# A two-layer attention block on one core: the third branch's output product as three fp32r products, and the branches' sum on pairs of chunks

## The diff under test

Both layers are changed alike. On TensorE, branch c's output goes the way of the other two: its weights are split into high and low parts, its rows (`o["c"]`) into `oa_hi` and `oa_lo`, and `branch_out` makes three fp32r products for each slice. Two chunks share a bank and are reported together. On VectorE, `branch_in` works on pairs of chunks (128x512), `split_y` too; the places of `sub_norm` and of `lower` among them are new, and the low parts of w_out's first four half-tiles are formed during branch c. ScalarE forms the four high tiles of branch c's weights and the high part of its rows, and those of the sum on pairs.

```diff
@@ -502,7 +502,7 @@
         names = ["cq", "ckv"] + [name + "1" * j for name in ("za", "qb") for j in range(2)] + ["kvb"] + \
                 [name + "1" * j for name in ("zb", "qc", "kc", "vc", "zc") for j in range(2)]
         for key in [(name, l) for name in names] + [("gcols", l, i) for i in range(12)] + \
-                [("wo" + br, l, i) for br in "ab" for i in range(2)] + [("out", l, i) for i in range(4)]:
+                [("wo" + br, l, i) for br in "abc" for i in range(2)] + [("out", l, i) for i in range(4)]:
             first[key] = len(uppers)
             uppers += [(key, j) for j in range(2)]
     upper_used = {}
@@ -521,7 +521,7 @@
 
     def o_parts(br):
 
-        return (oa_hi, oa_lo) if br == "a" else (h_upper, h_lo[:, 0:4])
+        return (h_upper, h_lo[:, 0:4]) if br == "b" else (oa_hi, oa_lo)
 
     def h_hi(c, n=1):
         t = (h_upper, h_upper2)[c // 4]
@@ -889,33 +889,25 @@
                 if n > 1 and us[n - 2][3]:
                     values(us[n - 2])
 
-        wo_slot = {}
+        wo_bank = {}
 
         def branch_out(br, l, c):
-            if br != "c":
-                tile, j = ("wo" + br, l, c // 4), c // 2 % 2
-                n, col = first[tile] + j, slice(P * (c % 2), P * (c % 2) + P)
-                if c == 0:
-                    pe.wait_ge(o_split, when(o_split, br, l))
-                if c % 2 == 0:
-                    pe.wait_ge(lower_ready, when(lower_ready, n))
-                b = claim("gemm", ("wo" + br, l, c), y_ready, br, l, c)
-                hi, lo = upper_tile(n), upper_source(n)[1]
-                for k in range(4):
-                    m = product(b[:, 0:S], (hi[:, k, col], lo[:, k, col]), [o_[:, k] for o_ in o_parts(br)], k == 0, k == 3)
-                m.then_inc(psum_ready, wrote("wo" + br, l, c))
-                if c % 2:
-                    upper_used[n] = ticks.counts["psum_ready"]
-                if c % 4 == 3:
-                    release(*tile)
-                return
-            if c % 4 == 0:
-                wo_slot[br] = take("wo" + br, l, c // 4)
-            w = wo_slot[br]
-            chunk(("wo" + br, l, c), "gemm", y_ready, (br, l, c), 4,
-                  lambda k: w[:, k, P * (c % 4):P * (c % 4) + P], lambda k: o[br][:, k])
+            tile, j = ("wo" + br, l, c // 4), c // 2 % 2
+            n, col = first[tile] + j, slice(P * (c % 2), P * (c % 2) + P)
+            if c == 0:
+                pe.wait_ge(o_split, when(o_split, br, l))
+            if c % 2 == 0:
+                pe.wait_ge(lower_ready, when(lower_ready, n))
+                wo_bank[br] = claim("gemm", ("wo" + br, l, c // 2), y_ready, br, l, c // 2)
+            hi, lo = upper_tile(n), upper_source(n)[1]
+            for k in range(4):
+                m = product(wo_bank[br][:, S * (c % 2):S * (c % 2) + S], (hi[:, k, col], lo[:, k, col]),
+                            [o_[:, k] for o_ in o_parts(br)], k == 0, k == 3)
+            if c % 2:
+                m.then_inc(psum_ready, wrote("wo" + br, l, c // 2))
+                upper_used[n] = ticks.counts["psum_ready"]
             if c % 4 == 3:
-                release("wo" + br, l, c // 4)
+                release(*tile)
 
         def modulation(l, i):
 
@@ -1036,8 +1028,6 @@
                 branch_out("b", l, c)
                 if c in (3, 4):
                     spread(("sub", l), 4 * (c - 3), 4, dve_step, "sub", l, 2 * (c - 3) + 1)
-            for c in range(4):
-                pe.wait_ge(o_ready, when(o_ready, "c", l, c))
             for c in range(KD):
                 branch_out("c", l, c)
             rows_of = [(("out", l, c), yo_ready, (("out", l, c // 2), c % 2)) for c in range(KD)]
@@ -1674,7 +1664,9 @@
                 modulation(*SLOW_SUMS[l, n])
 
         def upper_rows(br, l):
-            act.wait_ge(o_ready, when(o_ready, "b", l, 7))
+            act.wait_ge(o_ready, when(o_ready, "c", l, 3) if br == "c" else when(o_ready, "b", l, 7))
+            if br == "c":
+                act.wait_ge(psum_ready, when(psum_ready, "woa", l, 3))
             nc.scalar.activation(o_parts(br)[0], o[br], ACT.Copy).then_inc(o_upper_ready, tick(o_upper_ready, br, l))
 
         for l in range(L):
@@ -1813,12 +1805,17 @@
                 form_upper(first["wob", l, 0] + n)
             if l == 0:
                 modulation(1, 1)
+            form_upper(first["woc", l, 0])
             token_root("sub", l, n=8)
-            for n in range(PIECES):
-                form_upper(first["out", l, 0] + n)
-            for c in range(KD):
-                act.wait_ge(y_ready, when(y_ready, "sum", l, c))
-                nc.scalar.activation(h_hi(c), gates[:, c], ACT.Copy).then_inc(h_upper_ready, tick(h_upper_ready, "y", l, c))
+            form_upper(first["woc", l, 0] + 1)
+            upper_rows("c", l)
+            for n in range(2, PIECES):
+                form_upper(first["woc", l, 0] + n)
+            for c in range(0, KD, 2):
+                act.wait_ge(y_ready, when(y_ready, "sum", l, c // 2))
+                nc.scalar.activation(h_hi(c, 2), gates[:, c:c + 2], ACT.Copy)\
+                    .then_inc(h_upper_ready, two(h_upper_ready, "y", l, c))
+                form_upper(first["out", l, 0] + c // 2)
             act.wait_ge(mod_ready, when(mod_ready, "gpost", l))
             for c in range(KD):
 
@@ -2377,10 +2374,11 @@
             m = V.tensor_tensor(h_lo[:, a], h[:, a], h_hi(c, n).bitcast(F32), ALU.subtract)
             m.then_inc(h_split, two(h_split, name, l, c) if n > 1 else tick(h_split, name, l, c))
 
-        def split_y(l, c):
-            dve.wait_ge(h_upper_ready, when(h_upper_ready, "y", l, c))
-            V.tensor_tensor(h_lo[:, c], gates[:, c], h_hi(c).bitcast(F32), ALU.subtract)\
-                .then_inc(h_split, tick(h_split, "y", l, c))
+        def split_y(l, n):
+            c, pair = 2 * n, slice(2 * n, 2 * n + 2)
+            dve.wait_ge(h_upper_ready, when(h_upper_ready, "y", l, c + 1))
+            V.tensor_tensor(h_lo[:, pair], gates[:, pair], h_hi(c, 2).bitcast(F32), ALU.subtract)\
+                .then_inc(h_split, two(h_split, "y", l, c))
 
         def gate_gain(l):
 
@@ -2509,16 +2507,19 @@
             if l == 1:
                 gate_gain(1)
 
-            def branch_in(br, c):
-                b = psum(dve, "wo" + br, l, c)
-                dst = gates[:, c] if br == "a" else tmp[:, c % 2]
-                V.scalar_tensor_tensor(dst, gates[:, KD * "abc".index(br) + c], 1.0, b[:, 0:S], ALU.add, ALU.mult)\
-                    .then_inc(y_ready, tick(y_ready, br, l, c))
+            def branch_in(br, n):
+                b = psum(dve, "wo" + br, l, n)
+                pair = slice(2 * n, 2 * n + 2)
+                at_ = KD * "abc".index(br) + 2 * n
+                part = (tmp, probsT[:, 0])[n % 2]
+                V.scalar_tensor_tensor(gates[:, pair] if br == "a" else part, gates[:, at_:at_ + 2], 1.0,
+                                       b.rearrange("p (a s) -> p a s", a=2), ALU.add, ALU.mult)\
+                    .then_inc(y_ready, tick(y_ready, br, l, n))
                 if br != "a":
-                    dve.wait_ge(y_ready, when(y_ready, br, l, c))
-                    m = V.tensor_tensor(gates[:, c], gates[:, c], tmp[:, c % 2], ALU.add)
+                    dve.wait_ge(y_ready, when(y_ready, br, l, n))
+                    m = V.tensor_tensor(gates[:, pair], gates[:, pair], part, ALU.add)
                     if br == "c":
-                        m.then_inc(y_ready, tick(y_ready, "sum", l, c))
+                        m.then_inc(y_ready, tick(y_ready, "sum", l, n))
 
             def sub_norm(c):
                 r = spread_root("sub", l, first=4 * (c // 2))[:, S * (c % 2):S * (c % 2) + S]
@@ -2529,29 +2530,37 @@
                 V.scalar_tensor_tensor(o["c"][:, c], o["c"][:, c], 0.5, z["c"][:, c], ALU.mult, ALU.mult)\
                     .then_inc(o_ready, tick(o_ready, "c", l, c))
 
-            for c in range(KD):
-                branch_in("a", c)
-                if c == 0:
+            for n in range(4):
+                branch_in("a", n)
+                if n == 0:
                     lower_rows("b", l)
-                if c > 1 and c % 2 == 0:
-                    lower((("wob", l, (c // 2 - 1) // 2), (c // 2 - 1) % 2))
+                if n > 0:
+                    lower((("wob", l, (n - 1) // 2), (n - 1) % 2))
             lower((("wob", l, 1), 1))
-            for c in range(KD):
-                branch_in("b", c)
-                if c == 1:
+            for n in range(4):
+                branch_in("b", n)
+                if n == 0:
                     inverse_tokens("sub", l, n=8)
-                if c in (3, 4):
-                    sub_norm(2 * c - 6)
-                    sub_norm(2 * c - 5)
-                if c > 4 and c % 2:
-                    lower((("out", l, 0), c // 2 - 2))
-            for c in range(KD):
-                branch_in("c", c)
-                if c > 0:
-                    split_y(l, c - 1)
```

(23 more changed lines are left out.)

## The program it belongs to

```python
for l in range(DEPTH):                       # DEPTH = 2
    ...
    o_a = (mla_branch(...) * silu(za)) @ w_o_mla[l]      # (256 x 512) @ (512 x 1024)
    o_b = (swa_branch(...) * silu(zb)) @ w_o_swa[l]
    o_c = (diff_branch(...) * silu(zc)) @ w_o_diff[l]    # diff_branch ends in an RMS norm per head (g_sub)
    g = sigmoid(gcols).reshape(B, S, N_BRANCH, D)
    y = (g[:, :, 0] * o_a + g[:, :, 1] * o_b + g[:, :, 2] * o_c) @ w_out[l]
    x = x + gate * rms_norm(y, g_post[l])
```

## The kernel as it stood

| what | value |
|---|---|
| median of 3 runs (lowest, highest) | 2136.7 us (2134.66, 2137.38) |
| the profiled execution: its time, its span | 2132.88 us, 2131.0 us |
| busy: TensorE (PE), weight loads (PEld) | 2088.6 us (98%), 1876.8 us (88%) |
| busy: VectorE (DVE), ScalarE (ACT) | 1638.0 us (77%), 1289.3 us (61%) |
| granted TensorE clock, mean | 0.988 |
| chain that ended last: PE, DVE, ACT, DMA | 92%, 4%, 2%, 2% |

### Its profile

The page is one execution under the profiler, slowest core; times in us unless marked ns, Lnnn a source line. Parts: engine busy times, 40 slices in busy tenths (PEclk is TensorE's granted clock), DMA queues, the critical chain, the costliest instruction groups (busy, mean ns, idle before and its releaser), DMA issues.

```text
span 2131.0 us, 33431 instructions
## 1 busy us (share of the span) xinstructions
PE 2088.6 (98%) x12878; PEld 1876.8 (88%) x12878; DVE 1638.0 (77%) x1957; ACT 1289.3 (61%) x1568; POOL 52.6 (2%) x38
## 2 busy tenths in 40 slices
PE   5999999999999999999999999999999999999998
PEld 5899999999999989999998888888888888888886
DVE  6657985658885765556636899898989989898987
ACT  2645553655644654344635777777777777777776
POOL 0000000000000300000000000000000000000000
PEclk7999999999999999999999999999999999999999
DMA  9975455656335524554638999999999999999991
GB/s 292 244 237 171 157 152 137 144 179 197 113 125 168 165 80 158 178 180 136 204 120 316 375 369 362 375 361 380 358 376 358 364 370 368 373 366 370 368 364 60
DMA packets 313637, 541.77 MB, mean 254 GB/s; under 512 B 68028, under 2 KB 208240, under 8 KB 313528
## 3 DMA queue, kind: packets, MB, share of 16 engines
q1 hardware_dynamic: 306384, 530.81, 72.4%
q10 hardware_dynamic: 5704, 4.19, 0.7%
q0 software_dynamic: 1440, 5.24, 0.6%
HBM read 538.09 MB, written 2.12 MB: 253 GB/s over the span
## 4 chain that ended last, share of the span: by engine, by line
PE 92%; DVE 4%; ACT 2%; DMA 2%; issue 1%; ACTq 0%; SPq 0%; DVEq 0%
PE bank L722 26%; PE bank L724 26%; PE bank L723 26%; PE bank L669 2%; PE bank L875 1%; PE bank L1305 1%; PE bank L682 1%; PE bank L1420 1%; PE bank L707 1%; DMA ring<-in_w_in 1%; PE bank L858 1%; PE bank L848 1%; PE bank L1369 1%; DVE piece_lo L2577 1%; DMA ring<-in_w_ada 1%
## 5 line engine op out<-in xcount | busy, mean ns | idle before, releaser
L2840 DVE TENSOR_TENSOR w_lo<-pool,w_hi 128x2048 fp32r<-128x2048 f32 x336 | 766.3, 2291 | 92.9 <-ACT w_hi L2063 91.1
L2063 ACT ACTIVATE w_hi<-pool 128x2048 fp32r<-128x2048 f32 x336 | 641.6, 1918 | 155.9 <-PE bank L724 155.9
L722 PE MATMUL bank<-w_hi,xe_hi 128*128 128x512 f32 x896 | 354.5, 396 | 0.0
L724 PE MATMUL bank<-w_hi,xe_lo 128*128 128x512 f32 x896 | 349.6, 390 | 0.0
L723 PE MATMUL bank<-w_lo,xe_hi 128*128 128x512 f32 x896 | 349.1, 390 | 0.0
L722 PE MATMUL bank<-h_upper,upper 128*128 128x256 f32 x1056 | 312.3, 296 | 3.8 <-DVE h_lo L2377 3.2
L723 PE MATMUL bank<-h_lo,upper 128*128 128x256 f32 x1056 | 299.8, 284 | 0.0
L724 PE MATMUL bank<-h_upper,ring_lo 128*128 128x256 f32 x1056 | 299.7, 284 | 0.0
L2278 DVE TENSOR_TENSOR ring_lo<-ring,upper 128x1024 fp32r<-128x1024 f32 x148 | 180.0, 1222 | 103.3 <-ACT upper L1582 102.9
L2577 DVE TENSOR_TENSOR piece_lo<-ring,piece_hi 128x1024 fp32r<-128x1024 f32 x118 | 145.0, 1237 | 96.5 <-ACT piece_hi L1571 96.2
L722 PEld LDWEIGHTS bank<-h_upper,upper 128*128 128x128 f32 x1056 | 203.2, 192 | 6.6 <-issue 4.8
(11 more groups left out here) (419 smaller groups left out, 3434.1 us busy)
## 6 DMA issues: line engine op xcount, KB each, us to landing
pool<-in_od_exp_w SPq DMA_DIRECT2D x336, 1024.0 KB, 7.4
ring<-in_w_in SPq DMA_DIRECT2D x48, 1024.0 KB, 5.4
ring<-in_ev_ffn_w SPq DMA_DIRECT2D x33, 1024.0 KB, 5.4
ring<-in_w_ada SPq DMA_DIRECT2D x24, 1024.0 KB, 6.8
ring<-in_od_w_in SPq DMA_DIRECT2D x12, 1024.0 KB, 6.0
ring<-in_ev_w_in SPq DMA_DIRECT2D x10, 1024.0 KB, 5.4
ring<-in_w_in SPq DMA_DIRECT2D x32, 256.0 KB, 4.5
ring<-in_w_out SPq DMA_DIRECT2D x8, 1024.0 KB, 5.1
```

Of the source, the lines that this page charges most:

```text
L722: nc.tensor.matmul(b, left[0], right[0], start=first, stop=False, skip_group_check=True)
L724: return nc.tensor.matmul(b, left[1], right[0], start=False, stop=last, skip_group_check=True)
L2063: nc.scalar.activation(w_hi[q % 3], ring_slot(q), ACT.Copy)\
L2840: V.tensor_tensor(w_lo[q % 3], ring_slot(q), w_hi[q % 3].bitcast(F32), ALU.subtract)\
```

## Measured

The edit cost 0.93% of the run time.

The changed kernel takes 2153.07 us (median; 2150.4 to 2155.95) against 2135.68 us for the kernel before in the same comparison: 17.4 us more, a ratio of 1.0093 with a 95% interval of 1.0076 to 1.011. It is slower, as forecast, but 17.4 us stand where 9.3 us had been forecast from 2136.7 us, and the time lies 1.1 us above the range.

What follows compares the result with a forecast made beforehand. TensorE bounded the stretch and VectorE was to become the bound: its 23.6 us of work plus 2.8 us of waits ends at about 337 us, losing 4.6 us per layer, 9.2 in both, so 2146 us, likely 2140 to 2152.

Steps and rivals of the forecast that it cites:

- TensorE saves 2.3 us per layer: Branch c on TensorE: 96 fp32r products of 0.12 us, 11.5 us, replace fp32 products of 13.82 us.
- VectorE, given eight subtractions of 1.22 us beside its other work: Branch b's chunk 3 to w_out's third half-tile: VectorE becomes the bound, 25.0 us of work, taken as 23.6 with overlap.
- TensorE starts branch c 3.9 us late: Layer 0: TensorE starts branch c at about 321.9 us instead of 318.0, behind VectorE's work, and ends it at 333.5.
- A second wait before w_out's third product: After two of w_out's first three products (0.7 us), TensorE waits until 337.1 us for the third half-tile's low part.
- 4.6 us lost per layer in all: The stretch through branch c into w_out: 337.1 - 0.7 - 331.8 = 4.6 us lost in each layer, 9.2 in both.
- Every product at 0.12 us: Branch c on TensorE: the 96 fp32r products take 0.12 us each, so 11.5 us.
- 2.8 us for VectorE's own waits: Same stretch: some 2.8 us more go to VectorE's waits for TensorE within the order given, an estimate.
- a lower granted clock after the waits: After TensorE's waits: named, with longer waits, as what makes the upper part of the range; no size of its own.
- The forecast's other way out: VectorE's and ScalarE's added work hides in idle time, 2.3 us per layer saved whole: 2132 us; faster by over 0.2%: 0.05.

## Review

### Why the prediction had the direction and missed the size

The main cause of the 17.4 us: in the stretch where branch c's rows and weights have to be split, VectorE is given more to do (five subtractions of 1.22 us per layer) than TensorE saves (2.3 us), TensorE waits for it twice in each layer, and with each of these waits its granted clock falls to half. In the stretch of each layer that the change touches (from ScalarE's copy of branch b's rows to the first square of w_out's result; 50.18 and 49.29 us before, 59.16 and 58.10 us after), the waits come to 5.04 and 5.17 us net of TensorE's gain, and the low clock to 3.94 and 3.64 us, together 17.8 us.

- **TensorE saves 2.3 us per layer (13.82 us of fp32 products against 96 at 0.12 us).** Right at the full clock: with the two waits filled by products that nobody reads, the products stand 0.12 us apart. As the change stands, 24 of branch c's products in layer 0 ran at 0.21 us, all 96 took 14.08 us, and the saving was gone.
- **VectorE, given eight subtractions of 1.22 us beside its other work (five of them are new), becomes the bound.** Right in the main. With branch c's output put back to fp32 and only the pairs kept, the five are gone, the waits for split rows and half-tiles vanish, and the kernel takes 2138.96 us, ratio to the kernel before 1.0013 (1.0001 to 1.0026). The pairs with their order cost 0.9 us per layer in the stretch, which is part of the 5.04 and 5.17 us. VectorE is not the bound throughout: in the changed kernel it too stands idle, for 4.45 us, until branch c's first pair is done.
- **TensorE starts branch c 3.9 us late.** Right: it stood idle for 3.93 us until the low part of the rows was there. This wait is one of order on VectorE: with two of the four normalisations, a weight subtraction and the rows' subtraction moved ahead of branch b's last two pairs it fell to 0.87 us, and the kernel took 2144.36 us.
- **A second wait before w_out's third product, and 4.6 us lost per layer in all.** Near as the price of the waits alone: with both filled by products that nobody reads, so that VectorE's work was unchanged and the clock held, the stretch was 5.04 and 5.17 us longer than before.
- **Every product at 0.12 us, and 2.8 us for VectorE's own waits: the clock stays out of the sum.** This is the step that failed. The prediction named a lower granted clock after the waits only as a reason for the upper part of its range, with no term of its own, and that part left 6 us for it and for longer waits together; the clock alone took 7.6 us in the two layers. The trace after shows 0.50 (1.2 GHz) from 322 to past 328 us and again for about 3 us from 342.5 us, in layer 0. Branch c, from its first product to w_out's first product, took 14.08 us there against 11.62 us with the waits filled, and from the end of the second wait to the first square of w_out's result it was 9.04 against 7.55 us: 2.46 and 1.49 us, the 3.94 us by which filling the waits shortened the stretch, to rounding. The slow products also held back VectorE, whose operations for w_out begin with branch c's first pair: from branch b's second pair to w_out's third half-tile it waited 5.27 us for TensorE in layer 0, and 2.82 us with the waits filled, where the prediction had estimated 2.8 us without showing how. Filling both waits took the kernel to 2144.23 us, ratio 1.0041 (1.0029 to 1.0053): about 9 us more than before, where 9.3 us had been forecast without a term for the clock.

The Trainium skill, page "TensorE: Matmul & The Clock Gate", section "What's actually happening", describes two states of the array's clock, half and full, and says that recent activity decides between them; the trace agrees, with 0.50 or 1.00 in every window of 0.5 us from 318.5 to 347.5 us but the four in which the clock changed. The same page of the Trainium skill, section "Why this matters for your kernels", advises against long idle gaps between bursts of matmuls; here two gaps of 3.93 and 2.44 us each brought half the clock, and one of 0.87 us and one of 0.57 us did not.

The forecast's other way out, that added work on VectorE and ScalarE hides in idle time, did not happen: with the rows' subtraction moved forward, VectorE worked without a gap from branch b's second pair to w_out, and TensorE still waited 2.44 us.

### What to carry to other kernels

A product made of three cheaper ones moves work to the engine that splits the operands: set the added splits (here five of 1.22 us) against what TensorE saves (2.3 us) in the very stretch, not in the span, where VectorE was busy for only 77%. When a forecast puts waits of some microseconds on a TensorE that ran without a gap, give the low clock behind them a term of its own: here 3.6 to 3.9 us per layer on top of 5.0 to 5.2 us. Filling the waits, or ordering the other engine's work by what TensorE needs next, each gave back about half of the loss (2144.23 and 2144.36 us against 2153.07 us).

### What the runs showed of the hardware

The granted clock need not fall within the wait that brings it down. In the first wait it fell while TensorE stood still (1.00 up to 321.5 us, 0.50 from 322 us, the restart at 323.12 us). In the second, products ran at the full pace for 1.4 us after the restart at 340.97 us and only then fell to 0.21 us each (TensorE's instructions, layer 0):

```profile
342.26 0.28 PE L723 MATMUL bank<-h_lo,upper 128*128 128x256 f32 x1
342.38 0.38 PE L724 MATMUL bank<-h_upper,ring_lo 128*128 128x256 f32 x1
342.55 0.41 PE L722 MATMUL bank<-h_upper,upper 128*128 128x256 f32 x1
342.77 0.41 PE L723 MATMUL bank<-h_lo,upper 128*128 128x256 f32 x1
```

With the rows' subtraction moved forward, a wait of the same 2.44 us had the fall at its end, and the products were 0.21 us apart from the second on. The price was the same: from the restart to the first square of w_out's result it was 9.04 us in both kernels, against 7.55 us with the wait filled. So the price of a wait has to be looked for behind the restart too: in the changed kernel on 15 products that had waited for nothing.
